# Norm tables by two host-laid DMAs on SP's queue, no identity products ahead of the first norm, and the down product in two column halves

### What is the reference?

```python
def layer_norm(x, g, b):
    mu = mean(x, -1); var = mean((x - mu) ** 2, -1)
    return (x - mu) * rsqrt(var + LN_EPS) * g + b

def conv_ffn(h, w_up, conv_w, conv_b, w_down):
    gate, val = split(h @ w_up, 2)               # D_FF = 2816
    conv = conv_b + sum(conv_w[t] * shifted(gate, t) for t in range(3))
    return (silu(conv) * val) @ w_down

y = dilated_attention(x, attn_w_in, attn_w_out)
x = layer_norm(ALPHA * x + y, ln_g[0, 0], ln_b[0, 0])
x = layer_norm(ALPHA * x + conv_ffn(x, ...), ln_g[0, 1], ln_b[0, 1])
```

### Which lines change?

- The host lays the tables out: `ln_first` (128 rows of 1536 values, 768 KB: `g` and `b` of the first norm by halves, then by quarters for the halo) and `ln_second` (128 rows of 1024 values, 512 KB). SBUF tiles of the same names take the place of `lnp` and `lnh`.
- SP issues `ln_first` behind a wait for `v_done` and ahead of chunk 49 (`LATE`, the first chunk of a `raw_c` slot), and `ln_second` behind chunk 53. POOL issues no DMA any more. DVE waits for 16 instead of 64 on each table, and no longer for `halo_loaded`.
- The 8 identity products are gone.
- The down product of a unit is 8 products of 256 columns: part 0 into bank 4, part 1 into bank 5. In the last unit part 0 has its own semaphore `f_ready`, and DVE makes residual and statistics part by part.

```diff
-KEEP_WARM = 8
+LATE = min(n for n, s in SLOT.items() if s >= RAWS)
...
-            for n in range(MISC_AT, CHUNKS):
+            for n in range(MISC_AT, LATE):
                 load_chunk(n)
+
+            sp.wait_ge(v_done, UNITS)
+            sp.dma_start(ln_first[:, :], ln_first_in).then_inc(ln_loaded1, 16)
+            for n in range(LATE, CHUNKS):
+                load_chunk(n)
+                if n == LATE + RAW_C:
+                    sp.dma_start(ln_second[:, :], ln_second_in).then_inc(ln2_loaded, 16)
...
-            for _ in range(KEEP_WARM):
-                mm(bank[:, WARM_BANK, 0:P], ident[:, :], ident[:, :], start=True, stop=True)
...
-                w = rows(raw(n))
-                for f in range(2):
-                    for a in range(2):
-                        last = mm(bank[a * OWN:(a + 1) * OWN, F_BANK, :], hid[:, c % 2, f, :], w[:, f, a * S:(a + 1) * S],
-                                  start=c == 0 and f == 0, stop=c == UPS - 1 and f == 1, skip_group_check=True)
+                w = rows(raw(n)).rearrange("p f (a n) -> p f a n", a=2)
+                for part in range(2):
+                    cs = slice(part * QUARTER, (part + 1) * QUARTER)
+                    for f in range(2):
+                        for a in range(2):
+                            last = mm(bank[a * OWN:(a + 1) * OWN, F_BANK + part, 0:QUARTER], hid[:, c % 2, f, :], w[:, f, a, cs],
+                                      start=c == 0 and f == 0, stop=c == UPS - 1 and f == 1, skip_group_check=True)
+                    if part == 0 and c == UPS - 1:
+                        last.then_inc(f_ready, 1)
                 last.then_inc(down_done, 1)
...
-            dv.wait_ge(ln_loaded1, 64)
-            stt(z1[:, :], z1[:, :], small[:, 0, 24:25], lnp[:, 0, 0, :], ALU.subtract, ALU.mult).then_inc(centred, 1)
+            dv.wait_ge(ln_loaded1, 16)
+            stt(z1[:, :], z1[:, :], small[:, 0, 24:25], ln_first[:, 0:S], ALU.subtract, ALU.mult).then_inc(centred, 1)
...
-            dv.wait_ge(halo_loaded, 128)
...
-            dv.wait_ge(down_done, UPS)
-            stt(z1[:, :], x1[:, :], ALPHA, bank[:, F_BANK, :], ALU.mult, ALU.add).then_inc(z2_ready, 1)
-            dv.wait_ge(z2_ready, 1)
             for part, cs in enumerate(halves):
+                if part == 0:
+                    dv.wait_ge(f_ready, 1)
+                else:
+                    dv.wait_ge(down_done, UPS)
+                stt(z1[:, cs], x1[:, cs], ALPHA, bank[:, F_BANK + part, 0:QUARTER], ALU.mult, ALU.add).then_inc(z2_ready, 1)
+                dv.wait_ge(z2_ready, part + 1)
                 nc.vector.bn_stats(small[:, 2, 6 * part:6 * part + 6], z1[:, cs]).then_inc(stats2, 1)
...
-            load_norm(0, ln_loaded1)
-            for part, src in enumerate((ln_g, ln_b)):
-                for q in range(4):
-                    pool.dma_start(lnh[32 * q:32 * q + 32, part, :],
-                                   src[0, 0:1, q * QUARTER:(q + 1) * QUARTER].broadcast_to([32, QUARTER])).then_inc(halo_loaded, 16)
...
-            load_norm(1, ln2_loaded)
...
+    by_halves = lambda v: np.repeat(v.reshape(2, S), OWN, axis=0)
+    by_quarters = lambda v: np.repeat(v.reshape(4, QUARTER), 32, axis=0)
...
+        "ln_first": np.concatenate([by_halves(ln_g[0, 0]), by_halves(ln_b[0, 0]), by_quarters(ln_g[0, 0]), by_quarters(ln_b[0, 0])], axis=1),
+        "ln_second": np.concatenate([by_halves(ln_g[0, 1]), by_halves(ln_b[0, 1])], axis=1),
```

More of the change, by code:

```diff
@@ L188, in layer @@
 def layer(nc, w_qk, w_v, w_out, w_up, w_down, xt, xnat_in, xw_in, xback_in, xrow_in, xres_in, xhalo_in, key_tab, core_tab,
-          conv_in, ln_g, ln_b, ident_in, out):
+          conv_in, ln_first_in, ln_second_in, ident_in, out):
     es = ExitStack()
@@ L243, in layer @@
             raw_c = ft("raw_c", [P, RAW_C, CHUNK])
-            lnp = ft("lnp", [P, 2, 2, S])
-            lnh = ft("lnh", [P, 2, QUARTER])
+            ln_first = ft("ln_first", [P, 2 * S + 2 * QUARTER])
+            ln_second = ft("ln_second", [P, 2 * S])
             z1 = ft("z1", [P, S])
@@ L265, in layer @@
         OT_BANK, ATT_BANK, HALO_BANK, XT_BANK, XH_BANK = 0, 2, 5, 6, 4
-        UP_BANK, EDGE_BANK, F_BANK, WARM_BANK, FT_BANK = 0, 2, 4, 4, 6
+        UP_BANK, EDGE_BANK, F_BANK, FT_BANK = 0, 2, 4, 6
         GX = CONV - 1 + 2 * OWN
@@ L287, in layer @@
             sem(n) for n in ("halo_done", "z_ready", "ln_stats", "rstd_ready", "centred", "ln_loaded1", "ln_done"))
-        zh_ready, stats_halo, rstd_halo, centred_halo, halo_loaded, halo_normed, halo_turned = (
-            sem(n) for n in ("zh_ready", "stats_halo", "rstd_halo", "centred_halo", "halo_loaded", "halo_normed", "halo_turned"))
+        zh_ready, stats_halo, rstd_halo, centred_halo, halo_normed, halo_turned = (
+            sem(n) for n in ("zh_ready", "stats_halo", "rstd_halo", "centred_halo", "halo_normed", "halo_turned"))
         exponent, att_half, scaled_act = sem("exponent"), sem("att_half"), sem("scaled_act")
@@ L294, in layer @@
         tapped, gated, hidden_ready, down_done = (sem(n) for n in ("tapped", "gated", "hidden_ready", "down_done"))
+        f_ready = sem("f_ready")
         z2_ready, stats2, rstd2_ready, centred2, ln2_loaded, done2 = (
@@ L1104, in _ @@
             for cs in halves:
-                stt(x1[:, cs], z1[:, cs], small[:, 0, 26:27], lnp[:, 0, 1, cs], ALU.mult, ALU.add).then_inc(ln_done, 1)
+                stt(x1[:, cs], z1[:, cs], small[:, 0, 26:27], ln_first[:, S + cs.start:S + cs.stop], ALU.mult, ALU.add).then_inc(ln_done, 1)
             dv.wait_ge(halo_done, 1)
@@ L1114, in _ @@
             moments(1, stats_halo, 2)
-            dv.wait_ge(halo_loaded, 128)
-            stt(zh[:, :], zh[:, :], small[:, 1, 24:25], lnh[:, 0, :], ALU.subtract, ALU.mult).then_inc(centred_halo, 1)
+            stt(zh[:, :], zh[:, :], small[:, 1, 24:25], ln_first[:, 2 * S:2 * S + QUARTER], ALU.subtract, ALU.mult).then_inc(centred_halo, 1)
             dv.wait_ge(rstd_halo, 1)
             dv.wait_ge(centred_halo, 1)
-            stt(xh[:, :], zh[:, :], small[:, 1, 26:27], lnh[:, 1, :], ALU.mult, ALU.add).then_inc(halo_normed, 1)
+            stt(xh[:, :], zh[:, :], small[:, 1, 26:27], ln_first[:, 2 * S + QUARTER:], ALU.mult, ALU.add).then_inc(halo_normed, 1)
             def taps(c):
@@ L1157, in _ @@
             moments(2, stats2, 3)
-            dv.wait_ge(ln2_loaded, 64)
-            stt(z1[:, :], z1[:, :], small[:, 2, 24:25], lnp[:, 1, 0, :], ALU.subtract, ALU.mult).then_inc(centred2, 1)
+            dv.wait_ge(ln2_loaded, 16)
+            stt(z1[:, :], z1[:, :], small[:, 2, 24:25], ln_second[:, 0:S], ALU.subtract, ALU.mult).then_inc(centred2, 1)
             dv.wait_ge(rstd2_ready, 1)
@@ L1162, in _ @@
             for cs in halves:
-                stt(result[:, cs], z1[:, cs], small[:, 2, 26:27], lnp[:, 1, 1, cs], ALU.mult, ALU.add).then_inc(done2, 1)
+                stt(result[:, cs], z1[:, cs], small[:, 2, 26:27], ln_second[:, S + cs.start:S + cs.stop], ALU.mult, ALU.add).then_inc(done2, 1)
         @block.gpsimd
@@ L1191, in _ @@
             pool.wait_ge(exponent, 1)
-            pool.wait_ge(v_done, UNITS)
-            def load_norm(i, loaded):
-                for part, src in enumerate((ln_g, ln_b)):
-                    for half in range(2):
-                        pool.dma_start(lnp[half * OWN:(half + 1) * OWN, i, part, :],
-                                       src[0, i:i + 1, half * S:(half + 1) * S].broadcast_to([OWN, S])).then_inc(loaded, 16)
             def root(i):
                 return nc.gpsimd.tensor_tensor(small[:, i, 26:27], small[:, i, 25:26], small[:, i, 27:28], ALU.pow)
-            load_norm(0, ln_loaded1)
-            for part, src in enumerate((ln_g, ln_b)):
-                for q in range(4):
-                    pool.dma_start(lnh[32 * q:32 * q + 32, part, :],
-                                   src[0, 0:1, q * QUARTER:(q + 1) * QUARTER].broadcast_to([32, QUARTER])).then_inc(halo_loaded, 16)
             pool.wait_ge(ln_stats, 5)
@@ L1239 @@
         "conv": np.concatenate([conv_w[0].reshape(CONV * FT, P), conv_b[0].reshape(FT, P)]).T,
[L1240 removed]
+        "ln_first": np.concatenate([by_halves(ln_g[0, 0]), by_halves(ln_b[0, 0]), by_quarters(ln_g[0, 0]), by_quarters(ln_b[0, 0])], axis=1),
+        "ln_second": np.concatenate([by_halves(ln_g[0, 1]), by_halves(ln_b[0, 1])], axis=1),
+        "ident": np.eye(P, dtype=np.float32),
     }
@@ L1258 @@
     names = ("w_qk", "w_v", "w_out", "w_up", "w_down", "xt", "xnat", "xw", "xback", "xrow", "xres", "xhalo", "key_tab", "core_tab",
-             "conv", "ln_g", "ln_b", "ident")
+             "conv", "ln_first", "ln_second", "ident")
     args = [nc.dram_tensor(f"in_{n}", maps[0][n].shape, F32, kind="ExternalInput").ap() for n in names]
```

1 line of the change is left out of this document (removed).

### What does the profiler show before the change?

The page is one execution under the profiler, slowest core; times in us unless marked ns, Lnnn a source line. Parts: engine busy times, 40 slices in busy tenths (PEclk is TensorE's granted clock), DMA queues, the critical chain, the costliest instruction groups (busy, mean ns, idle before and its releaser), DMA issues.

```text
span 352.1 us, 7517 instructions; the slowest of 8 cores (346.4 to 352.1 us)
## 1 busy us (share of the span) xinstructions
PE 326.1 (93%) x3254; PEld 257.8 (73%) x3254; DVE 183.1 (52%) x369; ACT 101.0 (29%) x196; POOL 41.1 (12%) x60
## 2 busy tenths in 40 slices
PE   0899998999999999999999999999968999999991
PEld 0799987888788788878887899998645665665540
DVE  0034764845659195468976669885225122113134
ACT  1002352203131213314245567873101311111110
POOL 1011110311111131111100000000603000000001
PEclk9999999999999999999999999999996999999998
DMA  7999989982552606154299999994692999999931
GB/s 148 366 319 325 337 289 311 304 321 93 168 168 75 224 16 238 64 179 148 93 310 315 332 338 356 342 331 189 201 302 74 264 326 341 360 344 342 340 129 30
DMA packets 13448, 85.86 MB, mean 244 GB/s; under 512 B 1828, under 2 KB 2340, under 8 KB 3816
## 3 DMA queue, kind: packets, MB, share of 16 engines
q1 hardware_dynamic: 12616, 83.95, 71.6%
q0 software_dynamic: 640, 1.31, 1.6%
q10 hardware_dynamic: 160, 0.13, 0.1%
HBM read 85.12 MB, written 0.26 MB: 242 GB/s over the span
## 4 chain that ended last, share of the span: by engine, by line
PE 64%; issue 23%; DMA 7%; DVE 3%; POOL 1%; ACT 1%; SPq 0%; POOLq 0%; DVEq 0%; ACTq 0%
PE bank L426 9%; PE bank L428 8%; PE bank L427 8%; PE bank L454 6%; PE bank L475 6%; PE bank L585 4%; DMA lnp<-in_ln_b 4%; PE bank L459 4%; PE bank L592 4%; PE bank L594 3%; PE bank L593 3%; DMA raw_a<-in_w_qk 3%; PE bank L569 2%; PE bank L570 2%; PE bank L520 1%
## 5 line engine op out<-in xcount | busy, mean ns | idle before, releaser
L426 PE MATMUL bank<-xth,wh 128*128 128x512 f32 x128 | 51.6, 403 | 1.3 <-issue 1.3
L428 PE MATMUL bank<-xth,wl 128*128 128x512 f32 x128 | 49.9, 390 | 0.0
L427 PE MATMUL bank<-xtl,wh 128*128 128x512 f32 x128 | 49.9, 390 | 0.0
L592 PE MATMUL bank<-wh,yh 128*68 128x128 f32 x192 | 40.4, 243 | 2.3 <-DVE yl L1052 2.2
L1182 POOL TENSOR_TENSOR krot<-krot 128x512 f32<-128x512 f32 (+1 forms) x23 | 24.1, 1050 | 141.1 <-DVE krot L973 141.1
L594 PE MATMUL bank<-wh,yl 128*68 128x128 f32 x192 | 37.0, 225 | 0.0
L593 PE MATMUL bank<-wl,yh 128*68 128x128 f32 x192 | 37.0, 225 | 0.0
L454 PE MATMUL bank<-raw_a,xw 128*64 128x128 f32 x384 | 25.6, 288 | 9.9 <-DMA raw_a<-in_w_qk 9.9
L1129 DVE TENSOR_SCALAR cv<-bank,convp 128x64 f32<-128x64 f32 x22 | 6.5, 339 | 50.4 <-PE bank L735 50.4
L454 PEld LDWEIGHTS bank<-raw_a,xw 128*64 128x64 f32 x384 | 22.2, 144 | 13.7 <-issue 13.7
L1052 DVE TENSOR_TENSOR yl<-bank,yh 128x272 fp32r<-128x272 f32 (+1 forms) x32 | 25.4, 804 | 12.4 <-ACT yh L860 12.2
(11 more groups left out here) (133 smaller groups left out, 525.5 us busy)
## 6 DMA issues: line engine op xcount, KB each, us to landing
raw_a<-in_w_qk SPq DMA_DIRECT2D x23, 1024.0 KB, 9.4
raw_b<-in_w_up SPq DMA_DIRECT2D x13, 1024.0 KB, 20.6
raw_b<-in_w_v SPq DMA_DIRECT2D x8, 1024.0 KB, 13.2
raw_b<-in_w_down SPq DMA_DIRECT2D x5, 1024.0 KB, 22.1
raw_c<-in_w_up SPq DMA_DIRECT2D x5, 1024.0 KB, 28.5
raw_a<-in_w_v SPq DMA_DIRECT2D x4, 1024.0 KB, 8.1
raw_a<-in_w_up SPq DMA_DIRECT2D x4, 1024.0 KB, 16.5
raw_a<-in_w_out SPq DMA_DIRECT2D x3, 1024.0 KB, 26.8
```

The costliest lines, as they stand in the source:

```text
L426: mm(o, sh, mh, start=i == 0, stop=False)
L427: mm(o, sh, ml, start=False, stop=False)
L428: last = mm(o, sl, mh, start=False, stop=i == n - 1)
L592: mm(o, a, h, start=first, stop=False, skip_group_check=True)
```

### How fast was the old version?

| | |
|---|---|
| median of 3 runs | 355.25 us (354.9 to 355.49) |
| the profiled execution's own time | 354.76 us |
| its span (slowest core, core 7) | 352.1 us; the other 2.66 us lie around it |
| spans of the 8 cores | 346.4 to 352.1 us |
| PE busy, share of the span | 326.1 us, 93% |
| DVE / ACT / POOL busy | 183.1 / 101.0 / 41.1 us |
| DMA | 85.86 MB, mean 244 GB/s |

### Did it help?

The kernel now needs 2.4% less time.

The changed kernel takes 346.92 us, the median of 4 runs (346.5 to 347.18), against 355.37 us for the kernel before (4 runs, 354.9 to 356.15): a ratio of 0.9759 with an interval of 0.9739 to 0.9779. The forecast was 347.2 us. The profiled execution took 346.96 us. Further on, "the changed kernel" is this one, and its lines are those of its own listing, up to 13 higher than before: L670 is the projection of the own rows (L661 before), L679 of the halo (L670), L690 the turn of `x1` (L684), L713 the up product (L707), L754 the down product (L746), L1097 the moments (L1087), L1111 and L1171 the two centred products (L1101, L1159), L1175 the result (L1163), L1205 the root (L1201).

The account below looks back on a forecast made before the run. The late first-norm table, costing wait and clock, delays an FFN bound by PE. Core 4: 264.94 + 79.75 + 0.15 - 0.5 = 344.3 us span, 347.0 profiled, 347.2 forecast as median; range 345.6 to 350.5.

Parts of the forecast that it names:

- around the span: Profiled execution beyond the slowest core's span: 354.76 us against 352.1 before, 2.66 us taken as unchanged.
- The wait for the table: DVE ahead of the first centred product: 6.26 us of idling goes to nothing, 2.5 us or more to spare.
- Rival 3: At the first centred product: table lands with the chunks, near 268 us, giving 358.8 us; chance 0.04.
- The identity products: PE between halo product and turn of `x1`: removing them takes 2.05 us off the path.
- Rival 1: PE after the halo product: the clock falls anyway, costing 2.7 us, giving 349.9 us; chance 0.08.
- The slowest core: End of the span: core 4 at 344.3 us, its value stage ending 1.25 us later than core 7's.
- The slack of the chunks: DMA queue at value 10: landing 320.5 to 322.9 us, between 1.6 and 4 us to spare, costed at nothing.
- rival 2: FFN: chunks bind it, value 10 landing after 324.5 us; 348.5 us, or 352.7 if landings don't move; chance 0.07.
- the prediction's own list: Signs of being wrong: table wait, clock 0.5 after 259, PE idling for a chunk, down product above 1.94, root over 1.1 us.
- The split down product: Down product in two parts: +0.15 us for all units, 0.5 us less at the end, bounds 0.1 and 0.6.
- Rival 4: Split down product: its additional weight loads stand open, upper bound +12.3 us, giving 359.4 us; chance 0.03.
- The root: POOL's root in the first norm, after some 80 us of idling: 1.00 us, centred product done just before PE is free.

Follow-up runs that it names:

- e6: The changed kernel with the first table DMA behind chunks 49 to 52 instead of ahead of them: 358.12 us, ratio 1.0073.
- e7: The changed kernel with both tables issued by POOL, each one DMA of host-laid rows: 353.51 us, ratio 0.994.
- e12: The changed kernel with the 8 identity products back and the down product whole, on the third chip: 349.03 us.
- e3: The changed kernel with the 8 identity products put back between halo product and turn of `x1`: 358.56 us, ratio 0.9873.
- e2: The kernel before without its 8 identity products, nothing else changed: 362.5 us, ratio 0.9982.
- e8: The changed kernel with a spare root on POOL, unused, once part 0 of the last down product is done: 346.43 us, ratio 0.9748.
- e11: The changed kernel with DVE's wait for the second norm's root moved ahead of the centred product: 347.35 us.
- e10: The changed kernel with two further memsets of a spare tile at the start of POOL's program: 346.07 us.
- e5: The changed kernel with no edit, run again on the second chip: 346.8 us, ratio 0.9758.
- e9: The changed kernel with the down product whole, on the third chip: 346.69 us.
- e1: The changed kernel with the 8 identity products back and the down product whole, on the first chip: 357.12 us, ratio 0.9829.
- e4: The changed kernel with the down product whole, on the first chip: 355.95 us, ratio 0.9802.

### Why the prediction came out as it did

The forecast lay 0.3 us from the median (347.2 against 346.92). Its sum, for the core that ends last, beside the profiled execution:

| term | forecast (core 4) | measured (core 1) |
|---|---|---|
| start of the turn of `x1` | 260.27 | 260.44 |
| to the first up copy | 4.67 | 4.68 |
| to the result's first operation | 75.55 (75.90 + 0.15 - 0.5) | 75.82 |
| to the end of the span | 3.86 | 4.16 |
| around the span | 2.66 | 1.86 |
| sum | 347.0 | 346.96 |

- **The wait for the table** was the cause, and the place in SP's queue is what removes it: 6.26 us gone, landing 4.1 to 6.6 us after the issue (the forecast had 5.4 to 7.2). e6 and e7 show that neither the host-laid rows nor the single DMA would have done it. Rival 3 did not come: in every trace SP's DMAs landed in the order of their issue, so what the prediction cites from the Trainium skill, "DMA: Bandwidth & Descriptors", Queues, rings and completion order, did not show here.
- **The identity products** were on the path as costed: 1.8 us by the turn (e12, e3) and 2.3 us by the totals, for 2.05 forecast. That they could go without the clock's falling depended on the table (e2). Rival 1 did not come, as no gap was left. The argument against it, that a gap of 2.02 us was borne, was thinner than it looked: in the same trace gaps of 2.32 and 2.35 us lost the clock (rows at the end).
- **The slowest core** was to be the one whose value stage ends last. That was core 4 before and is core 6 after, whose turn of `x1` starts at 260.60; core 1, at 260.44, ended last only by its stall.
- **The slack of the chunks was mis-sized.** The prediction took 1.6 to 4 us for value 10 and costed the queue at nothing. Measured it is 0.4 to 3.1 us on seven cores and below zero on core 1, which pays 0.41 us: the mildest form of rival 2. From the issue of chunk 53 to the landing of value 10 it took 57.8 to 61.3 us, where I had 56.8 to 59.2. I had written that chunk 53 finds the queue still busy, and it did: on core 1 the queue was busy until about 266 us and the issue came at 265.11. But the new data did not follow at once. From 266 to 268 us the share is 0.28, and over the stretch 265 to 275 us it is 0.84, so some 1.6 us of that ran without data. By the prediction's own list a PE that stands ahead of the up product for a chunk is a sign of being wrong; this one came, in small.
- **The split down product** costs 0.1 us over the units (forecast 0.15) and gives 0.58 at the end (forecast 0.5, bounds 0.1 to 0.6): 75.41 us from the first up copy to the result on the seven cores without a stall, where 75.55 was forecast. Rival 4, open weight loads, did not come: 1.95 us for x16, 0.01 above what the prediction named as the limit.
- **The root** was sized rightly, 0.93 and 0.99 us for 1.00, for a wrong reason. "After some 80 us of idling" is not why: e8 and e11 show 0.55 us after 72 and 75 us. The Trainium skill, "SBUF — State Buffer", Terms, says that DVE and GpSimd share a port pair which one of them holds for a whole instruction while the other is blocked. The rows agree: 0.55 us without DVE's product beside it (e11), 0.99 with.
- **The end after the result** was taken as unchanged and grew by 0.3 us, the closing barrier (e10). The 0.17 us by which the turn started later are the value stage's: SP's first issue behind `v_done` came at 248.65 on core 1, and at 248.47 on core 4 before.
- **Two errors cancelled.** The path on the chip's slowest core came out 0.75 us longer than forecast (0.17 + 0.01 + 0.27 + 0.30), and what lies around the span 0.8 us shorter: 1.86 instead of 2.66 us. In e5, e6, e8, e9 and e10 it is 1.7 to 1.85 too, in e11 and e12 2.1 and 2.4. The 2.66 us were a single draw: in 12 other executions of the kernel before, on the second chip, it is 1.74 to 2.89. What sets it is open. The 0.2 us that the forecast added from the profiled execution to the median were not there either (346.96 and 346.92). So the total is nearer than the steps were, by luck.

### What carries over to other kernels?

A small load that a whole stage waits for belongs ahead of the bulk on the bulk's own queue, issued at the same wait; a queue of its own does not shield it from the bulk (e7), nor does a tidier layout. Filler work that keeps the clock up (here the identity products) is worth its place only as long as there is a gap: first close the gap, then take the filler out; the other way round gained nothing here (e2). After moving a stage forward, count the slack of the last transfers again on every core; here it was the slowest core that ran out of it.

### What did the runs show of the hardware?

- **A small root on POOL is as long as DVE lets it be.** In the changed kernel it ends 0.41 us after the end of DVE's product over two SBUF operands that started just ahead of it: core 1, product 258.64 to 259.38, root 258.87 to 259.80; core 0 at the end, 337.94 to 338.68 and 338.10 to 339.09. Where DVE runs no such product it takes 0.55 to 0.57 us (e6, e7, e8, e11).
- **POOL's last two barrier instructions lay 0.42 or 0.08 us apart**, by the instructions that stand ahead of them. With 65 instructions in POOL's program it was 0.40 to 0.43, with 67 (e7, e8, e10) and 81 (the kernel before) 0.08. Two memsets that nothing needs moved it (e10). What in the chip makes the difference stays open.
- **Two queues do not share evenly.** In e7 on core 7 the table on POOL's queue landed at 262.05, between the second and third of SP's chunks (259.72 and 264.03). By the packets of the trace its data began 4.7 us after its issue (4.1 to 6.1 on the eight cores), and from issue to landing 0.79 MB came by the one queue and some 3.0 MB by the other: a fifth of the traffic, and about a third once its data had begun.
- **A third clock.** On the first of the further chips (e1 to e4) all kernels had stretches of 4 to 15 us at 0.8125 of the clock with PE dense, as in the rows of e1, at the same times on both cores of a pair. In the profiled executions on the other chips no such stretch stands. The Trainium skill, "TensorE: Matmul & The Clock Gate", Part 1, names a peak-current limit of 13/16 when three cores of a die run dense, held while the load lasts. On the one chip the rate agrees (0.8125) but it came and went under the same load; the others, with all eight cores dense, don't show it.
- **Gaps of PE that kept the clock** were 1.39 and 1.93 us (e7), 2.29 us (e2), and 2.02 and 2.31 us (the kernel before); gaps of 2.32 and 2.35 us in the kernel before lost it, and so did all of 3.23 us and more. Cores 0 and 6 of the kernel before:

```profile
263.81 0.83 PE L684 MATMUL bank<-ident,x 128*128 128x128 f32 x4 [2.31 <-DVE x L1105]
...
262.65 0.83 PE L684 MATMUL bank<-ident,x 128*128 128x128 f32 x4 [2.32 <-DVE x L1105]
```

From 263 to 266 us core 0 had 1.00 of the clock and core 6 0.57; the step to the up copy took 4.67 and 6.23 us. 2.31 and 2.32 us are too near each other for the length of the gap alone to decide; what else does is open.
